# Order of the work at the borders between sub-layers of a decoder trunk: fourth unit in halves, low-part products two tiles later

## What was changed

In the loop over tiles of the first round, the products with x_lo (units 0 and 1) are placed two tiles behind those with x_hi, and a block of unit 2 follows each of them, so that all eight of its blocks are in the loop (before: four). The low part of the next section's fourth unit is made by VectorE in two halves, behind the scaling of tiles 5 and 7, in place of once ahead of the first tile. SUM_AFTER, which places input_sum among the blocks that follow the loop, stays 6.

```diff
+LO_BEHIND = 2
 SUM_AFTER = 6
...
-                early, c = DT_ // 2 if behind_norm else 0, cols()
+                early, c = DT_ if behind_norm else 0, cols()
...
-                for k in range(DT_):
-                    if behind_norm:
-                        n["gained"] += 1
-                        pe.wait_ge(hg_hi_ready, n["gained"])
-                    else:
-                        pe.wait_ge(x_ready, base + k + 1)
-                    for s in (0, 1):
-                        o, wh, wl = w_parts(s, k)
-                        nc.tensor.matmul(o, wh, x_hi[:, k, c], start=(k == 0), stop=False)
-                        nc.tensor.matmul(o, wl, x_hi[:, k, c], start=False, stop=False)
-                    if early and k % 2:
-                        block_of_unit(2, k // 2)
-                    if behind_norm:
-                        pe.wait_ge(x_ready, base + k + 1)
-                    for s in (0, 1):
-                        o, wh, wl = w_parts(s, k)
-                        last = nc.tensor.matmul(o, wh, x_lo[:, k, c], start=False, stop=(k == DT_ - 1))
-                        if k == DT_ - 1:
-                            last.then_inc(unit_used, 1)
+                behind = LO_BEHIND if behind_norm else 0
+                for step in range(DT_ + behind):
+                    if step < DT_:
+                        if behind_norm:
+                            n["gained"] += 1
+                            pe.wait_ge(hg_hi_ready, n["gained"])
+                        else:
+                            pe.wait_ge(x_ready, base + step + 1)
+                        for s in (0, 1):
+                            o, wh, wl = w_parts(s, step)
+                            nc.tensor.matmul(o, wh, x_hi[:, step, c], start=(step == 0), stop=False)
+                            nc.tensor.matmul(o, wl, x_hi[:, step, c], start=False, stop=False)
+                    if step >= behind:
+                        k = step - behind
+                        if behind_norm:
+                            pe.wait_ge(x_ready, base + k + 1)
+                        for s in (0, 1):
+                            o, wh, wl = w_parts(s, k)
+                            last = nc.tensor.matmul(o, wh, x_lo[:, k, c], start=False, stop=(k == DT_ - 1))
+                            if k == DT_ - 1:
+                                last.then_inc(unit_used, 1)
+                        if early:
+                            block_of_unit(2, k)
                 for at, (s, k) in enumerate([(2, k) for k in range(early, DT_)] + [(3, k) for k in range(DT_)]):
                     if at == SUM_AFTER and behind_norm:
                         input_sum(sum_cut)
                     block_of_unit(s, k)
...
-                if fourth_unit_by_vector(sec):
+
+                def fourth_unit(part):
                     after = following[sec.name_key]
-                    w = slice(0, after.blocks * P)
-                    dve.wait_ge(hi_ready, after.start + 4)
-                    dve.wait_ge(lo_ready, after.start + 3)
-                    nc.vector.tensor_tensor(w_lo[:, 3, w], raw[:, 3, w], w_hi[:, 3, w], ALU.subtract).then_inc(lo_ready, 1)
+                    half = after.blocks // 2 * P
+                    w = slice(half * part, half * part + half)
+                    if part == 0:
+                        dve.wait_ge(hi_ready, after.start + 4)
+                        dve.wait_ge(lo_ready, after.start + 3)
+                    made = nc.vector.tensor_tensor(w_lo[:, 3, w], raw[:, 3, w], w_hi[:, 3, w], ALU.subtract)
+                    if part == 1:
+                        made.then_inc(lo_ready, 1)
...
                     if then and k >= LAG:
                         low_part(*then, k - LAG)
+                    if k in (5, 7) and fourth_unit_by_vector(sec):
+                        fourth_unit((k - 5) // 2)
```

## The program it belongs to

```python
for i in range(DEPTH):
    g = norm_gains[i]
    h = h + 0.5 * _rmsnorm(_swiglu(_rmsnorm(h, g[0, 0]), ffn_w_in[i, 0], ffn_w_out[i, 0]), g[0, 1])
    u = _rmsnorm(h, g[1, 0])
    ...
    h = h + _rmsnorm(m, g[1, 1])
    h = h + 0.5 * _rmsnorm(_swiglu(_rmsnorm(h, g[2, 0]), ffn_w_in[i, 1], ffn_w_out[i, 1]), g[2, 1])

def _swiglu(h, w_in, w_out):
    gate, up = jnp.split(h @ w_in, 2, axis=-1)
    return (jax.nn.silu(gate) * up) @ w_out
```

## Where the time went without the edit

| what | value |
|---|---|
| median of 3 runs | 2425.44 us |
| span of the profiled execution (its page gives no other time of its own) | 2423.7 us |
| mean granted TensorE clock, share of full speed | 0.984 |
| TensorE (PE) busy | 2273.8 us, 94% |
| GpSimd (POOL) busy | 1884.8 us, 78% |
| VectorE (DVE) busy | 1308.0 us, 54% |
| ScalarE (ACT) busy | 1023.0 us, 42% |
| share of PE in the chain that ended last | 74% (POOL 9%, DVE 7%, issue 6%) |

### One profiled run, no edit

How to read it: one execution, slowest core, us unless ns; L and a number is a source line. 1 busy time by engine, 2 the same in 40 slices (tenths; PEclk the granted TensorE clock), 3 DMA queues, 4 the chain that set the end, 5 groups by cost and what they waited for, 6 DMA issues and landing times.

```text
span 2423.7 us, 54541 instructions
## 1 busy us (share of the span) xinstructions
PE 2273.8 (94%) x20814; PEld 2209.7 (91%) x20814; DVE 1308.0 (54%) x1892; ACT 1023.0 (42%) x1501; POOL 1884.8 (78%) x1365
## 2 busy tenths in 40 slices
PE   6999999999999889999999788678999999999997
PEld 6999989999998889999999677668999999998997
DVE  5752147744762436753773966736761773335762
ACT  4344345344344435344443543325343434445442
POOL 6997838997997708997898597746997889755996
PEclk9999999999999989999999889999999999999999
DMA  5564524553554404564554332013555455433563
GB/s 181 174 198 133 184 65 149 174 199 122 181 188 134 138 15 147 174 203 128 172 192 154 97 115 85 3 37 105 182 191 165 147 176 195 141 121 99 184 197 110
DMA packets 89944, 348.74 MB, mean 144 GB/s; under 512 B 9968, under 2 KB 11760, under 8 KB 89712
## 3 DMA queue, kind: packets, MB, share of 16 engines
q1 hardware_dynamic: 89840, 347.31, 44.5%
HBM read 346.22 MB, written 1.05 MB: 143 GB/s over the span
## 4 chain that ended last, share of the span: by engine, by line
PE 74%; POOL 9%; DVE 7%; issue 6%; ACT 3%; DMA 0%; POOLq 0%; DVEq 0%; SPq 0%; ACTq 0%
PE bank L320 22%; PE bank L321 22%; PE bank L322 22%; POOL w_lo L1435 6%; POOL h L1463 3%; PE bank L734 1%; ACT w_hi L1051 1%; DVE cs L1902 1%; PE bank L587 1%; DVE k_ L1993 0%; DVE m L1678 0%; PE bank L588 0%; DVE a_ L2003 0%; DVE zneg L1753 0%; DVE zraw L1749 0%
## 5 line engine op out<-in xcount | busy, mean ns | idle before, releaser
L1435 POOL TENSOR_TENSOR w_lo<-raw,w_hi 128x512 fp32r<-128x512 f32 (+4 forms) x1156 | 1704.3, 1506 | 421.5 <-ACT w_hi L1051 403.5
L320 PE MATMUL bank<-x_hi,w_hi 128*128 128x272 f32 (+1 forms) x3280 | 953.3, 291 | 24.0 <-POOL w_lo L1435 12.6
L322 PE MATMUL bank<-x_hi,w_lo 128*128 128x272 f32 (+1 forms) x3280 | 948.3, 289 | 0.0
L321 PE MATMUL bank<-x_lo,w_hi 128*128 128x272 f32 (+1 forms) x3280 | 948.0, 289 | 0.0
L1051 ACT ACTIVATE w_hi<-raw 128x1024 fp32r<-128x1024 f32 (+2 forms) x608 | 667.0, 1116 | 252.7 <-PE bank L322 231.1
L320 PEld LDWEIGHTS bank<-x_hi,w_hi 128*128 128x128 f32 x3280 | 621.7, 190 | 32.9 <-issue 15.1
L322 PEld LDWEIGHTS bank<-x_hi,w_lo 128*128 128x128 f32 x3280 | 621.5, 189 | 0.0
L321 PEld LDWEIGHTS bank<-x_lo,w_hi 128*128 128x128 f32 x3280 | 621.1, 189 | 0.2
L320 PE MATMUL bank<-hid_hi,w_hi 128*128 128x272 f32 (+1 forms) x1408 | 404.1, 287 | 0.0
L322 PE MATMUL bank<-hid_hi,w_lo 128*128 128x272 f32 (+1 forms) x1408 | 403.7, 287 | 0.0
L321 PE MATMUL bank<-hid_lo,w_hi 128*128 128x272 f32 (+1 forms) x1408 | 403.0, 286 | 0.0
(11 more groups left out here) (315 smaller groups left out, 2435.1 us busy)
## 6 DMA issues: line engine op xcount, KB each, us to landing
raw<-in_ffn_in SPq DMA_DIRECT2D x352, 512.0 KB, 3.4
raw<-in_ffn_out SPq DMA_DIRECT2D x128, 704.0 KB, 4.1
raw<-in_sb_in SPq DMA_DIRECT2D x48, 512.0 KB, 3.4
raw<-in_rw_in SPq DMA_DIRECT2D x24, 512.0 KB, 3.5
raw<-in_sb_out SPq DMA_DIRECT2D x16, 512.0 KB, 3.4
raw<-in_mla_out SPq DMA_DIRECT2D x8, 512.0 KB, 3.6
raw<-in_rw_lora SPq DMA_DIRECT2D x8, 512.0 KB, 3.6
raw<-in_rw_out SPq DMA_DIRECT2D x8, 512.0 KB, 3.7
```

The lines of the kernel that those rows point to most:

```text
L320: nc.tensor.matmul(o, wh, xh[:, k, cols()], start=start, stop=False)
L321: nc.tensor.matmul(o, wh, xl[:, k, cols()], start=False, stop=False)
L322: last = nc.tensor.matmul(o, wl, xh[:, k, cols()], start=False, stop=stop)
L1435: part = nc.gpsimd.tensor_tensor(w_lo[:, s, w], raw[:, s, w], w_hi[:, s, w], ALU.subtract)
```

## Timing with the edit

The kernel now needs 0.78% more time.

Four runs of each kernel on the same chips gave a median of 2445.69 us (2442.01 to 2448.87) for the changed kernel and 2426.99 us (2423.95 to 2429.38) for the one before. The ratio is 1.0078, with a 95% interval of 1.0061 to 1.0094. The change is slower by 18.7 us. The profiled execution has a span of 2441.0 us (own time 2442.77 us), and the mean granted clock is 0.98 where it was 0.984.

A forecast was written before the change was run, and what follows sets the result against it. TensorE's stream was taken to set the time except at ten borders and the first rounds behind them. Seven swiglu borders (12), two stick-breaking (1.3 each), first round (0.5) and latent border (-0.3) gave about +14, 2439 us, range 2429 to 2445.

The forecast's parts named there:

- the place of the input sum: At a swiglu border, the input sum comes four blocks (12 products) later on the path, costing 1.5 us.
- The rival that later releases of units 0 and 1 set the loss: Follow-up's rival: second round waits as long for low parts despite the earlier sum; ratio 1.0065 to 1.008; no chance given.
- The gaps from the two-tile lag: First round at a swiglu border: delayed low-part products no longer fill waits for second and third x_hi, about 0.6 us.
- The earlier start: Swiglu border: taking VectorE's whole fourth unit from ahead of the first scaling starts it about 0.3 us earlier.
- The forecast's three terms for a swiglu border: Earlier start -0.3, first-round gaps +0.6, later input sum +1.5; given as about 1.7 us per border, seven times.
- the two stick-breaking ones: Two stick-breaking borders, forecast to cost about 1.3 us each.
- The time up to the first zero: The very first round, forecast to cost about 0.5 us.
- the latent border: Border of the latent attention, forecast at about -0.3 us.

## Afterwards

### Why the direction was forecast rightly and the size too low

**The main cause is the place of the input sum.** The forecast said that the sum would come four blocks (12 products, 1.5 us) later, because all of unit 2 was moved into the loop while the sum kept its place "after six blocks of what follows". It would then have too little work behind it to cover the root, the normalization and the bank's release. That is what the runs show. The sum alone moved back by four blocks in the old kernel gave 2440.20 us against 2427.65 (ratio 1.0050); of that, about 1 us can stem from the time mixing, whose sum the same constant moves and the change does not. The changed kernel with the sum four blocks earlier fell from a ratio of 1.0078 to 1.0031. At one border of the changed kernel the sum begins 1.95 us later than before, and the swiglu behind it takes 1.74 us longer (207.57 against 205.83 us). TensorE waits 0.95 us for the bank at the second round, and ScalarE's and GpSimd's work for the third round stays behind by the rest.

**The rival that later releases of units 0 and 1 set the loss** falls as the main cause. With releases as before and only the sum late, the loss was there (1.31 us per border). It is the next limit, though: with the sum put earlier, 0.90 us per border stays. GpSimd's low parts of the second round then still begin 15.32 us after the border's zero (before 13.76), and TensorE waits 1.20 us for w_lo at the third round (before 0.61). How much of these 0.90 us is the release, and how much the altered meeting of VectorE and GpSimd, was not tried.

**The gaps from the two-tile lag** were forecast at 0.6 us and measured as 0.43 + 0.24 us of waiting for the second and third x_hi. **The earlier start** was forecast at 0.3 us and measured at 0.26. The forecast's three terms for a swiglu border add up to 1.8 us (it wrote 1.7); the sum came 1.95 us later and the border cost 1.74 us. From zero to zero the seven swiglu stretches cost 11.56 us (forecast 12) and the two stick-breaking ones 1.64 and 0.70 us (forecast 1.3 each). The time up to the first zero grew by 0.48 us (forecast 0.5), but this bears the term out little: with the halves alone, whose first round is that of before, it was 1.38 us shorter.

**The step that failed is the latent border**, forecast at about -0.3 us, as if the earlier start were the only effect there; its stretch grew by 3.78 us. The step had two faults. First, no time was to be gained at the start. In the kernel before, the border's fourth unit, 768 columns wide, ended at 777.48 us and the inverse root at 777.50 us. Second, this border's first round takes all three products of a tile together and so waits for x_lo, and the halves stand in front of x_lo. The timelines of VectorE and ScalarE at that border, the sixth tile (the row at 784.21) before the change:

```profile
776.52 0.96 DVE L1673 TENSOR_TENSOR w_lo<-raw,w_hi 128x768 fp32r<-128x768 f32 x1 [0.29 <-ACT w_hi L1051]
777.10 0.40 ACT L1065 ACTIVATE bank<-std 128x272 f32<-128x272 f32 x1
777.60 0.50 DVE L1678 SCALAR_TENSOR_TENSOR m<-m,gains,bank 128x272 f32<-128x272 f32 x1
...
784.21 0.64 DVE L1592 SCALAR_TENSOR_TENSOR x_lo<-h,gains,x_hi 128x272 fp32r<-128x272 f32 x1 [0.29 <-ACT x_hi L1094]
```

and after it, with a wait of TensorE behind the first half (the sixth tile is the first of the last three):

```profile
782.94 0.50 DVE L1689 SCALAR_TENSOR_TENSOR m<-m,gains,bank 128x272 f32<-128x272 f32 x1 [1.37 <-ACT bank L1070]
...
787.33 1.12 DVE L1681 TENSOR_TENSOR w_lo<-raw,w_hi 128x384 fp32r<-128x384 f32 x1
...
789.42 0.59 PE L321 MATMUL bank<-x_hi,w_hi 128*128 128x272 f32 x1 [0.92 <-DVE x_lo L1597]
...
790.22 1.12 DVE L1681 TENSOR_TENSOR w_lo<-raw,w_hi 128x384 fp32r<-128x384 f32 x1
791.26 1.31 DVE L1597 SCALAR_TENSOR_TENSOR x_lo<-h,gains,x_hi 128x272 fp32r<-128x272 f32 x3
```

From the first scaling to the sixth x_lo it was 6.61 us, and now it is 8.32 us. TensorE also ran longer at the lower clock. In the two kernels' stretches (columns: stretch, us, busy and count of PE, PEld, DVE, ACT, POOL, granted clock, DMA share, GB/s), before:

```profile
784.00:788.00 4.00, 3.88 (x16) 3.30 (x17) 3.17 (x5) 2.92 (x7) 2.31 (x3) 0.57 0.02 4
```

and after:

```profile
787.00:796.00 9.00, 7.67 (x30) 6.63 (x30) 8.62 (x13) 5.10 (x12) 6.05 (x7) 0.50 0.16 46
```

A share of 0.50 is the 1.2 GHz level. From the start of the border's inverse root to the first square of the latents it was 17.13 us before and 19.42 us after (+2.29). How much of this the halves cost can only be bounded. The changed kernel with the sum four blocks earlier has the same work at this border and the same 8.32 us from the first scaling to the sixth x_lo, yet took 18.21 us (+1.08):

```profile
780.53 0.40 ACT L1070 ACTIVATE bank<-std 128x272 f32<-128x272 f32 x1
...
798.74 0.43 ACT L1061 ACTIVATE sq<-lat 128x272 f32<-128x272 f32 x1 [0.51 <-DVE lat L1616]
```

Its clock was back at 1.00 some 12 us after the root, that of the changed kernel only 15 us after it. The kernel before with the halves alone took 18.55 us (+1.42). With the new loop alone, where this border is as before, it was 17.00 us; with only the sum late, where it is as before too, 17.67 us. So this border was 1.1 to 2.3 us longer in the three kernels with the halves (0.5 us at the least, against the 17.67), and 1.21 of the 2.29 us is a difference between two kernels with the same work there, whose clocks differ. The other 1.5 of the 3.78 us belong to a second fall of the clock at 834 to 838 us, which none of the four other changed kernels' profiles shows (they have 1.00 there). So it isn't shown to come from the change:

```profile
834.00:838.00 4.00, 4.00 (x20) 3.86 (x20) 3.73 (x10) 0.00 (x0) 0.00 (x0) 0.57 0.28 108
```

The terms of the forecast, 14.8 us when added up and given as about +14, become about +17.2 us in the profiled spans: 4.08 us more at the latent stretch, 0.70 us less at the swiglu and stick-breaking stretches, and 0.92 us less in the time-mixing stretch. That last one isn't shown to come from the change: with the halves alone, which leave the time mixing as it was, that stretch was 4.73 us shorter. The medians differ by 18.7 us. The range ended at 2445 us and the median lies 0.7 us above it. That excess is small beside the spread of the changed kernel's four runs (2442.01 to 2448.87 us), and the kernel before measured 1.55 us more beside it than where the forecast started (2426.99 against 2425.44 us). Without the 2.29 us at the latent border the same median would lie inside.

**The halves were costed for one loop.** The forecast gave them nothing but the gain at the start. Under the new loop this is right at a swiglu border: there they give 0.28 us (207.57 us from border to border, against 207.85 with the new loop alone). With the old loop they cost 1.15 us per swiglu border (kernel with the halves alone 2434.61 us, ratio 1.0029), because TensorE then waits 0.69 and 0.20 us for x_lo, and the latent border, which has no lag, is of that kind. So the loop's lag and the halves do fit each other; it is the sum's place that was not moved along with them.

### What to carry to other kernels

A position counted in blocks ("after six of what follows") changes its meaning when the list it counts in changes: after moving work ahead of such a point, look at what is still behind it, and set it by the time that its result needs (here 2.3 us from the sum to the freed bank, against 0.75 us of products left). When an engine's queue is full of work that doesn't depend on each other, the order decides which other engine's chain starts late; find the product whose result others wait for, and don't let fillers in front of it. And work that is put "between the tiles" of another engine is costed with what it meets there, and at every border that shares the code, also those whose loop isn't changed.

### What was not expected of the hardware

Each half of the fourth unit took as long as the whole did. Alone, the 128x1024 subtraction took 1.22 us; between the tiles, the 128x512 half took 1.26 us while GpSimd was adding the residual:

```profile
1142.31 6.69 POOL L1468 TENSOR_TENSOR h<-h,m 128x272 f32<-128x272 f32 x7 [4.10 <-DVE m L1689]
```

GpSimd's seven additions took 6.45 us before and 6.69 us now, so VectorE bore the most of it. By the whole units of 768 and 1024 columns (0.96 and 1.22 us), 512 columns would take about 0.70 us alone, an estimate; so some 0.56 us came on top per half. The second half began at 1148.29 us, while the last addition ran to 1149.00 us, and ended 0.55 us after that. This agrees with the Trainium skill, "SBUF — State Buffer", section "Who interferes with whom": a VectorE instruction with two inputs in SBUF contends with a GpSimd instruction that reads SBUF, and the order of issue decides which of the two blocks. The added 0.56 us lies within one GpSimd addition (0.96 us on average).

The second is how much the clock differs at one and the same code. At the latent border TensorE had gaps of 0.2 to 0.3 us at four tiles before, and gaps of up to 0.92 us after. The granted share was 0.57 over 4 us in the first case and 0.50 over 9 us in the second. But the changed kernel with the sum earlier, with the same work and gaps of up to 0.91 us there, was back at 1.00 after 12 us in place of 15, so the gaps alone do not set how long it lasts. The swiglu border, with a wait of 0.95 us for gs between 1153 and 1158 us, stayed at 1.00.
